# Sums of squared keys as pairs of fp32r products, turns as transpositions, and a rotation's sine on GpSimd, in an eight-core attention and pooling block

## The chip, the cores and the metric

The kernel runs on all 8 cores of one Trainium2 chip. Each core has a TensorE (PE, with PEld for its weight loads), a VectorE (DVE), a ScalarE (ACT), a GpSimd (POOL) and a queue engine (SP) that issues the loads. The metric is the device time, in microseconds, of the slowest core.

## What is computed

The reference, cut to what matters; x is 512 x 2048, w_in 2048 x 6144, and all data are float32:

```python
h = rms_norm(x, norm_w)
q, k, v, g_a, u_p, g_p = split(h @ w_in)           # each 512 x 1024
# 8 heads, each with two query/key halves of 64 and one value of 128
q, k = rms_norm(q, q_norm_w), rms_norm(k, k_norm_w)  # over each 64
q, k = rope_partial(q), rope_partial(k)            # first 16 of 64 turned by cos, sin
p = softmax(q @ k.T / 8)                           # one for each half
a = p[first half] - lam * p[second half]
o = rms_norm(a @ v, subln_w) * (1 - lam_init)
y = (centred_mean(u_p, 2, 4, 8, 16) - u_p) @ w_pool * pool_scale
out = x + concat([o * silu(g_a), y * silu(g_p)]) @ w_out
```

## The kernel before

Each core owns 64 of the 512 rows and computes their output; the keys of all 512 rows are computed on every core. A matrix of float32 goes through TensorE either as it is, in four passes, or as three products in fp32r of a rounded high part and the low part that is left: hi by hi, hi by lo, lo by hi.

`ORDER` is a list of 130 tiles of 512 KB, and TensorE works through it. K0 to K15 are keys tiles, four to a round, each round two heads: 24 fp32r products 128x512 from `xt_hi`, `xt_lo` (x, turned, scaled) and `w_hi`, `w_lo` (the weights). Between keys tiles stand own tiles, in float32: Q (queries), P (pool gate), U (pool, from `d_whole`), G (attention gate), W. After K15 come the rest of G, ten O tiles (output), sixteen V tiles with the products `z_step`, six O and sixteen A tiles. `tasks(n)` puts small jobs behind tile n: `key_sum` (squares of keys summed over 64), `turn` (turns 128x512 by products with the identity), `score`, `attend` (turns the probabilities and combines the two halves by a product with `combine`).

Every engine goes through a list written out by hand, in order. For keys, ScalarE rounds `w_hi` (`split_hi`) and VectorE subtracts (`split_lo`), two tiles deep. A round's keys are then copied from the accumulators (`k_copy`), squared, summed, rotated (`k_partner`, `k_cos`, `k_sin`, `k_rotated`) and split; `k_means` and `k_root` give the inverse root of the mean square, by which `row_max` multiplies the scores. GpSimd scales own rows and then works out `d_whole` in four steps (`pool_rows`), each wanted by four U tiles. SP issues loads in the order of the list; the sixteen tiles from G14 on (`e_raw`) lie where x was, and wait for K15. The names in the rows: `sq` squares, `kn` keys, `rot` shuffled keys, `g` roots, `ps` accumulators.

Of the kernel before, what the change touches and what calls it, by code (L numbers as in the profile page):

```python
# [5 lines left out]
F32 = mybir.dt.float32  # L6
# [30 lines left out]
K_STEPS = 4  # L37

# [56 lines left out]
def out_slot(s):  # L95
# [11 lines left out]
def hybrid_rows(nc, t):  # L107
    with ExitStack() as ctx:
# [48 lines left out]
        g, _ = fixed("g", [P, 2, 2, SEQ])  # L157
# [9 lines left out]
        combine, _ = fixed("combine", [P, 2, OWN])  # L167
        diff, _ = fixed("diff", [P, H, OWN])
        eps_row, eps_at = fixed("eps_row", [P, SEQ])
# [7 lines left out]
        ident_r, _ = fixed("ident_r", [P, P])  # L177
        stack_l, _ = fixed("stack_l", [P, OWN])
# [6 lines left out]
        stack_i = consts[:, C_STACK:C_STACK + OWN]  # L185
# [30 lines left out]
        def scratch(use):  # L216
# [5 lines left out]
        piece_in = [sem(f"piece_in{i}") for i in range(K_STEPS)]  # L222
# [9 lines left out]
        eps_set, ident_scaled = sem("eps_set"), sem("ident_scaled")  # L232
        halo_mean, halo_exped, halo_scaled = sem("halo_mean"), sem("halo_exped"), sem("halo_scaled")
        pool_step = sem("pool_step")
        own_copied, turned, gate_copied = sem("own_copied"), sem("turned"), sem("gate_copied")
# [5 lines left out]
        k_mean, k_rstd = sem("k_mean"), sem("k_rstd")  # L241
        k_ready, k_hi_ready, k_lo_ready = sem("k_ready"), sem("k_hi_ready"), sem("k_lo_ready")
        scored, max_ready, exp_done, combine_ready = (sem("scored"), sem("max_ready"), sem("exp_done"),
                                                      sem("combine_ready"))
# [19 lines left out]
        def raw_landed(n):  # L264

            return raw_in[SLOT[n]], 16 * len([m for m in LOADS[1:LOAD_AT[n] + 1] if SLOT[m] == SLOT[n]])
# [8 lines left out]

        def splits(T):

            return T + K_STEPS

# [3 lines left out]
        def attention(h):  # L283
            return ps[:, scratch(f"a{h}")[0], 0:ST * OWN].rearrange("p (s q) -> p s q", s=ST)
# [7 lines left out]
        def _(pool):  # L292
# [47 lines left out]

            pool.wait_ge(xt_hi_ready, KT)
# [4 lines left out]
            for c in range(KT // D_STEPS):  # L346
                pool_rows(c)

        @block.sync
        def _(sp):  # L350
# [22 lines left out]

            for k in range(K_STEPS):
                load_xt(k)
                cols = slice(k * KCOLS, (k + 1) * KCOLS)
                sp.dma_start(raw[:, 0, cols], t["w_first"][k]).then_inc(piece_in[k], 16)  # L377
            load_tile(at(1))
            for k in range(K_STEPS, KT):
                load_xt(k)  # L380
                if k == 6:
                    load_tile(at(2))
                if k == 9:
                    load_tile(at(3))
# [32 lines left out]
        def _(pe):  # L417
# [10 lines left out]
            def turn(bank, slot, moving):  # L428

                for j in range(ST):  # L430
                    last = mm(ps[:, bank, j * P:(j + 1) * P], stack[:, slot, j * P:(j + 1) * P], moving, True, True)
                return last

            def k_tile(T):
# [4 lines left out]
                for i in range(K_STEPS):  # L439
                    k = quarter * K_STEPS + i  # L440
                    if T == 0:
                        pe.wait_ge(w_hi_ready, i + 1)
                    elif i == 0:
                        pe.wait_ge(w_hi_ready, splits(T))
# [10 lines left out]
                    if T == 0:  # L455
                        pe.wait_ge(w_lo_ready, i + 1)
# [941 lines left out]
```

## Time and profile before

| | |
|---|---|
| median of 3 runs | 288.5 us (288.22 to 313.74) |
| the profiled execution | 287.71 us |
| its span, slowest core | 285.6 us (284.7 to 285.6 over the cores) |
| TensorE busy | 273.2 us, 96% of the span |
| VectorE, GpSimd, ScalarE busy | 157.1, 93.5, 90.8 us |
| moved | 78.88 MB, 276 GB/s over the span |

The span runs from the first to the last instruction of a core; 2.1 us of the execution lie outside it. TensorE's share is a mean over stages, and an instruction counts as busy from its modelled start to its modelled end, while several overlap: a stage's price is read from the starts of consecutive rows.

### The profile page before, as it was taken

How to read it: one execution, taken by the hardware profiler on the slowest of the kernel's cores; microseconds unless marked ns; L12 is line 12 of the kernel's file. 1: busy time of each engine (PE TensorE's matmuls, PEld its weight loads, DVE VectorE, ACT ScalarE, POOL GpSimd, SP SyncE). 2: the span in 40 equal slices, each digit the busy share in tenths (PEclk: the TensorE clock that was granted, in tenths of full speed). 3: DMA queues.
4: the chain of work that ended last, by engine and by line, in shares of the span. 5: the costliest groups of instructions: out<-in, count | busy, mean ns of one | idle time of the engine just before them, and what ended most of it. 6: DMA issues, size and time to landing. Idle time of an engine off the chain costs nothing.

```text
span 285.6 us, 3870 instructions; the slowest of 8 cores (284.7 to 285.6 us)
## 1 busy us (share of the span) xinstructions
PE 273.2 (96%) x1468; PEld 176.7 (62%) x1468; DVE 157.1 (55%) x223; ACT 90.8 (32%) x138; POOL 93.5 (33%) x99
## 2 busy tenths in 40 slices
PE   3789999999999999999999999999999999999995
PEld 2568674664645657776686664435878787776231
DVE  1599775996499798248883007684333333320201
ACT  4798711404341604262522002435311111101100
POOL 3487000699899898019950000000000000000000
PEclk9979999999999999999999999999999999999999
DMA  7999999949999979459996997999999999999501
GB/s 170 310 319 332 310 317 314 311 139 266 304 318 346 309 256 257 180 173 251 328 307 206 298 276 177 303 338 324 334 349 345 310 322 343 338 341 343 206 37 37
DMA packets 23777, 78.88 MB, mean 276 GB/s; under 512 B 2768, under 2 KB 3664, under 8 KB 23760
## 3 DMA queue, kind: packets, MB, share of 16 engines
q1 hardware_dynamic: 23616, 78.63, 86.3%
q8 instruction: 12, 0.20, 0.3%
q14 instruction: 5, 0.04, 0.1%
q10 hardware_dynamic: 144, 0.01, 0.0%
HBM read 78.11 MB, written 0.52 MB: 275 GB/s over the span
## 4 chain that ended last, share of the span: by engine, by line
PE 71%; DVE 14%; DMA 9%; ACT 2%; SPq 1%; issue 1%; DVEq 0%; ACTq 0%
PE ps L419 71%; DMA e_raw<-in_w_tiles 6%; DMA raw<-in_w_tiles 3%; DVE w_lo L943 1%; DVE g L1087 1%; DVE sq L1085 1%; DVE sq L1086 1%; SPq L377 1%; DVE q_lo L1058 1%; SPq L366 1%; DVE rot L1097 1%; DVE small L1115 0%; DVE rot L1090 0%; DVE sq L1076 0%; DVE probs L1112 0%
## 5 line engine op out<-in xcount | busy, mean ns | idle before, releaser
L419 PE MATMUL ps<-xt_hi,w_hi 128*128 128x512 f32 x128 | 42.8, 416 | 5.4 <-ACT w_hi L719 3.3
L419 PE MATMUL ps<-raw,own_h 128*64 128x512 f32 x184 | 42.4, 598 | 0.0
L419 PE MATMUL ps<-xt_lo,w_hi 128*128 128x512 f32 x128 | 40.7, 399 | 0.6 <-DVE xt_lo L954 0.6
L419 PE MATMUL ps<-xt_hi,w_lo 128*128 128x512 f32 x128 | 40.5, 398 | 0.2 <-DVE w_lo L943 0.2
L1166 DVE TENSOR_SCALAR z_st<-ps,vecs 128x512 f32<-128x512 f32 x16 | 12.0, 751 | 38.4 <-PE ps L419 38.4
L419 PEld LDWEIGHTS ps<-xt_hi,w_hi 128*128 128x128 f32 x128 | 24.0, 194 | 14.5 <-issue 5.0
L419 PEld LDWEIGHTS ps<-xt_lo,w_hi 128*128 128x128 f32 x128 | 24.6, 193 | 6.4 <-DVE xt_lo L954 1.0
L419 PEld LDWEIGHTS ps<-xt_hi,w_lo 128*128 128x128 f32 x128 | 24.5, 192 | 6.0 <-DVE w_lo L943 0.7
L419 PE MATMUL ps<-at_hi,xs_hi 128*128 128x512 f32 x64 | 26.0, 406 | 0.0
L419 PEld LDWEIGHTS ps<-raw,own_h 128*64 128x64 f32 x184 | 12.3, 136 | 21.9 <-issue 21.1
L419 PE MATMUL ps<-at_lo,xs_hi 128*128 128x512 f32 x64 | 25.3, 396 | 0.0
L943 DVE TENSOR_TENSOR w_lo<-raw,w_hi 128x1024 fp32r<-128x1024 f32 x15 | 18.9, 1257 | 9.3 <-ACT w_hi L713 8.9
L828 ACT CAST xs_hi<-xs_raw 128x512 fp32r<-128x512 f32 x16 | 9.8, 620 | 40.2 <-PE ps L419 40.0
L300 POOL TENSOR_SCALAR own_h<-xt_raw,vecs 128x64 f32<-128x64 f32 x16 | 15.8, 993 | 11.8 <-DMA xt_raw<-in_x_cols 10.5
L419 PE MATMUL ps<-at_hi,xs_lo 128*128 128x512 f32 x64 | 17.5, 395 | 0.0
L1069 DVE COPY kn<-ps 128x1024 f32<-128x1024 f32 x4 | 4.9, 1223 | 21.5 <-PE ps L419 21.5
L713 ACT CAST w_hi<-raw 128x1024 fp32r<-128x1024 f32 x15 | 15.6, 1038 | 2.5 <-DMA raw<-in_w_tiles 1.8
L419 PE MATMUL ps<-e_raw,gate_t 128*64 128x512 f32 x64 | 15.2, 600 | 0.3 <-DMA e_raw<-in_w_tiles 0.3
L419 PE MATMUL ps<-raw,d_whole 128*64 128x256 f32 x128 | 14.8, 381 | 0.0
L419 PEld LDWEIGHTS ps<-at_hi,xs_hi 128*128 128x128 f32 x64 | 12.0, 188 | 4.4 <-issue 1.8
L954 DVE SCALAR_TENSOR_TENSOR xt_lo<-xt_raw,vecs,xt_hi 128x512 fp32r<-128x512 f32 x16 | 11.9, 754 | 4.3 <-ACT xt_hi L723 4.3
L419 PEld LDWEIGHTS ps<-at_hi,xs_lo 128*128 128x128 f32 x64 | 12.0, 188 | 2.9
(158 smaller groups left out, 402.0 us busy)
## 6 DMA issues: line engine op xcount, KB each, us to landing
raw<-in_w_tiles SPq DMA_DIRECT2D x97, 512.0 KB, 9.8
e_raw<-in_w_tiles SPq DMA_DIRECT2D x32, 512.0 KB, 18.5
xt_raw<-in_x_cols SPq DMA_DIRECT2D x16, 256.0 KB, 7.0
xs_raw<-in_x_slices SPq DMA_DIRECT2D x8, 512.0 KB, 18.9
raw<-in_w_first SPq DMA_DIRECT2D x4, 128.0 KB, 5.5
consts<-in_consts SPq DMA_DIRECT2D x1, 512.0 KB, 12.8
x_own<-in_x_own SPq DMA_DIRECT2D x1, 512.0 KB, 18.2
consts<-in_consts SPq DMA_DIRECT2D x1, 360.0 KB, 8.3
```

The source lines that it names most:

```text
L300: nc.gpsimd.tensor_scalar(own_h[:, k, :], xt_raw[:, k % XT_SLOTS, 0:OWN], nw[:, k:k + 1], None, ALU.mult).then_inc(own_h_ready, 1)
L366: sp.dma_start(xt_raw[:, k % XT_SLOTS, :], t["x_cols"][k]).then_inc(xt_in[k % XT_SLOTS], 16)
L377: sp.dma_start(raw[:, 0, cols], t["w_first"][k]).then_inc(piece_in[k], 16)
L419: return nc.tensor.matmul(dst, lhs, rhs, start=start, stop=stop, skip_group_check=True)
L713: nc.scalar.copy(w_hi[:, T % SPLIT, :], raw_tile(n)).then_inc(w_hi_ready, 1)
L828: nc.scalar.copy(xs_hi[:, k % 2], xs_raw[:, k]).then_inc(xs_hi_ready, 1)
L943: tt(w_lo[:, T % SPLIT, :], raw_tile(at(T)), w_hi[:, T % SPLIT, :].bitcast(F32), ALU.subtract).then_inc(w_lo_ready, 1)
L954: stt(out=xt_lo[:, k, :], in0=xt_raw[:, k % XT_SLOTS, :], scalar=nw[:, k:k + 1], in1=xt_hi[:, k, :].bitcast(F32), op0=ALU.mult, op1=ALU.su ...
L1058: ins = tt(q_lo[rows, :, rows], q_t[rows, :].rearrange("p (h q) -> p h q", h=H), q_hi[rows, :, rows].bitcast(F32), ALU.subtract)
L1069: nc.vector.tensor_copy(kn[:, :, :], ps[:, K_BANK:K_BANK + 2, :]).then_inc(k_copied, 1)
L1085: chain(tt(sq[:, :, :], sq[:, :, :], root, ALU.mult))
L1166: ts(z_st[:, k % Z_SLOTS], turned_bank(Z_BANK[k % 2]), nw[:, k:k + 1], None, ALU.mult).then_inc(z_ready, 1)
```

## The change

Seven edits. (1) `key_sum` takes the squares as a rounded part `g_r` and a rest `sq_r`, two fp32r products with `ones_r`, in place of one in float32; ScalarE gets a rounding (`g_r`) and VectorE a subtraction (`sq_low`) per round, and the sums stand behind the next keys tile: after K5, K8, K12 where they stood ahead of it. (2) `turn` uses TensorE's transposition; the row scale that came with the scaled identity goes into ScalarE's copy. (3) `attend` is eight transpositions for two heads; the probabilities are scaled in full first (`weigh_rows` for `combine_rows`), and VectorE adds the two halves afterwards (`at_read`, two operations a head, ahead of `at_scale`). (4) `k_sin` of rounds 1 to 3 goes to GpSimd, behind `pool_rows` 1, 2 and 3, whose first waits for `tables`. (5) K1 is loaded in four pieces between pieces of x. (6) Lists of VectorE and ScalarE are reordered around this. (7) The constants lose 64 columns.

```diff
             def key_sum(h):
                 bank = take(f"msum{h}")
                 pe.wait_ge(consts_in, 16)
-                pe.wait_ge(k_squared, h // 2 + 1)
-                mm(ps[:, bank, :], pair_ones, sq[:, h % 2, :], True, True).then_inc(k_summed, 1)
+                pe.wait_ge(ones_r_ready, 1)
+                pe.wait_ge(sq_lo_ready, h // 2 + 1)
+                mm(ps[:, bank, :], ones_r[:, :], g_r[:, h // 2 % 2, h % 2, :], True, False)
+                mm(ps[:, bank, :], ones_r[:, :], sq_r[:, h % 2, :], False, True).then_inc(k_summed, 1)
...
             def attend(h):
 
                 bank = take(f"a{h}")
-                pe.wait_ge(combine_ready, h + 1)
-                for b in range(ST):
-                    last = mm(ps[:, bank, b * OWN:(b + 1) * OWN], probs[:, h % 2, b * P:(b + 1) * P],
-                              combine[:, h % 2, :], True, True)
-                last.then_inc(at_done, 1)
+                pe.wait_ge(weights_ready, h + 1)
+                turn(bank, probs[:, h % 2, :]).then_inc(at_done, 1)
...
-                if n == at(4, 5):
+                if n == at(5):
                     key_sum(0)
                     key_sum(1)
...
+            def k_sin(r):
+                pool.wait_ge(k_shuffled, r + 1)
+                tt(rot[:, :, :], rot[:, :, :], sinkw[:, :].unsqueeze(1).to_broadcast([P, 2, SEQ]), ALU.mult
+                   ).then_inc(k_sined, 1)
+
...
+            pool.wait_ge(tables_done, 1)
+            pool_rows(0)
+            pool_rows(1)
+            k_sin(1)
+            pool_rows(2)
+            k_sin(2)
+            pool_rows(3)
+            k_sin(3)
...
+            def at_read(h):
+
+                dve.wait_ge(at_done, h + 1)
+                both = attention(h)
+                chain(nc.vector.tensor_copy(at_scaled_sb[:, :, h, :], both[:, 1]))
+                chain(tt(at_scaled_sb[:, :, h, :], both[:, 0], at_scaled_sb[:, :, h, :], ALU.add))
+                dve.sem_inc(read_out[scratch(f"a{h}")[0]], 1)
...
-            def k_rotated():
+            def k_rotated(r):
+                if r:
+                    dve.wait_ge(k_sined, r)
                 tt(kn[:, :, :], kn[:, :, :], rot[:, :, :], ALU.add).then_inc(k_ready, 1)
```

TensorE behind K4, before: five own tiles, the two sums of round 0, and the first products of K5.

```order
L419 MATMUL ps<-raw,own_h 64x512 x10
L419 MATMUL ps<-sq,consts 128x512 x2
L419 MATMUL ps<-xt_hi,w_hi 128x512 x2
L419 MATMUL ps<-xt_lo,w_hi 128x512 x2
L419 MATMUL ps<-xt_hi,w_lo 128x512 x2
```

TensorE at the end of K5, in the changed kernel.

```order
L435 MATMUL ps<-xt_lo,w_hi 128x512 x2
L435 MATMUL ps<-xt_hi,w_lo 128x512 x2
L435 MATMUL ps<-g_r,ones_r 128x512
L435 MATMUL ps<-sq_r,ones_r 128x512
L435 MATMUL ps<-g_r,ones_r 128x512
L435 MATMUL ps<-sq_r,ones_r 128x512
L435 MATMUL ps<-raw,own_h 64x512 x10
```

The sums moved from ahead of K5 to behind it; the five own tiles that follow, and K6, stand as before.

VectorE in the second round, before: from `k_copy` to the end of the queries' rotation (`q_chain` roots, `q_turned` and `q_rot` queries).

```order
L1069 COPY kn<-ps 128x1024
L1090 STREAM_SHUFFLE rot<-kn 128x1024
L1036 TENSOR_SCALAR q_chain<-ps 128x512
L1094 TENSOR_TENSOR kn<-kn,consts 128x1024
L1097 TENSOR_TENSOR rot<-rot,consts 128x1024
L1030 SCALAR_TENSOR_TENSOR q_rot<-q_rot,q_chain 128x512
L1031 SCALAR_TENSOR_TENSOR q_chain<-q_rot,q_chain 128x512
L1045 TENSOR_TENSOR q_turned<-q_turned,q_chain 128x512
L1046 STREAM_SHUFFLE q_rot<-q_turned 128x512
L1050 TENSOR_TENSOR q_turned<-q_turned,consts 128x512
L1051 TENSOR_TENSOR q_rot<-q_rot,consts 128x512
L1052 TENSOR_TENSOR q_turned<-q_turned,q_rot 128x512
```

VectorE at the same place in the changed kernel.

```order
L1088 COPY kn<-ps 128x1024
L1055 TENSOR_SCALAR q_chain<-ps 128x512
L1119 STREAM_SHUFFLE rot<-kn 128x1024
L1049 SCALAR_TENSOR_TENSOR q_rot<-q_rot,q_chain 128x512
L1050 SCALAR_TENSOR_TENSOR q_chain<-q_rot,q_chain 128x512
L1064 TENSOR_TENSOR q_turned<-q_turned,q_chain 128x512
L1065 STREAM_SHUFFLE q_rot<-q_turned 128x512
L1069 TENSOR_TENSOR q_turned<-q_turned,consts 128x512
L1070 TENSOR_TENSOR q_rot<-q_rot,consts 128x512
L1071 TENSOR_TENSOR q_turned<-q_turned,q_rot 128x512
L1098 TENSOR_TENSOR sq_r<-sq,g_r 128x1024
L1124 TENSOR_TENSOR kn<-kn,consts 128x1024
```

The product with the sine is gone, the one with the cosine stands behind the queries, and the rest of the squares (`sq_r`) is taken between the two.

GpSimd between the second and the third pooling step, before.

```order
L328 TENSOR_TENSOR row_b<-row_b,consts 128x4x2x8
L329 TENSOR_SCALAR row_b<-row_b 128x4x64
L330 TENSOR_TENSOR d_whole<-row_b,row_x 128x4x64
L316 TENSOR_TENSOR row_x<-xt_hi,xt_lo 128x4x8
L317 TENSOR_TENSOR row_x<-xt_hi,xt_lo 128x4x72
```

GpSimd at the same place in the changed kernel.

```order
L336 TENSOR_SCALAR row_b<-row_b 128x4x64
L337 TENSOR_TENSOR d_whole<-row_b,row_x 128x4x64
L350 TENSOR_TENSOR rot<-rot,consts 128x1024
L323 TENSOR_TENSOR row_x<-xt_hi,xt_lo 128x4x8
L324 TENSOR_TENSOR row_x<-xt_hi,xt_lo 128x4x72
```

The sine of round 1, one operation 128x1024, stands between the two steps.

## Rows read from the trace of the kernel before

**Rows 1.** the chain that ended last, in order of time: start us, us, what

```profile
107.43 72.63 PE ps L419 x404
...
180.65 17.69 DMA e_raw<-in_w_tiles
...
198.39 67.14 PE ps L419 x474
```

**Rows 2.** TensorE in order of time, second keys tile: start us, us, instruction, [idle before]

```profile
15.96 1.22 PE L419 MATMUL ps<-xt_lo,w_hi 128*128 128x512 f32 x2 [0.59 <-DVE xt_lo L954]
...
18.68 0.68 PE L419 MATMUL ps<-xt_lo,w_hi 128*128 128x512 f32 x2
```

**Rows 3.** stretches, core 0: us, TensorE busy (count), granted clock, DMA share, GB/s

```profile
16.00:18.00 2.00, 2.00 (x5) 0.50 0.99 232
```

**Rows 4.** ScalarE in order of time: the last piece of x

```profile
29.75 0.72 ACT L723 ACTIVATE xt_hi<-xt_raw,vecs 128x512 fp32r<-128x512 f32 x1 [0.99 <-DMA xt_raw<-in_x_cols]
```

**Rows 5.** TensorE in order of time, first round's end to the seventh keys tile

```profile
33.37 1.94 PE L419 MATMUL ps<-raw,own_h 128*64 128x512 f32 x8
...
47.15 1.98 PE L419 MATMUL ps<-sq,consts 128*128 128x512 f32 x4
...
54.54 4.51 PE L419 MATMUL ps<-raw,own_h 128*64 128x512 f32 x20
...
58.98 0.73 PE L419 MATMUL ps<-xt_hi,w_hi 128*128 128x512 f32 x2
...
60.41 0.73 PE L419 MATMUL ps<-xt_hi,w_lo 128*128 128x512 f32 x2 [0.23 <-DVE w_lo L943]
```

**Rows 6.** VectorE in order of time, first round's mean squares and low part

```profile
48.31 0.69 DVE L1076 SCALAR_TENSOR_TENSOR sq<-ps,eps_row 128x512 f32<-128x512 f32 x1 [2.64 <-PE ps L419]
...
59.13 1.23 DVE L943 TENSOR_TENSOR w_lo<-raw,w_hi 128x1024 fp32r<-128x1024 f32 x1
```

**Rows 7.** TensorE in order of time, from attention of heads 0 and 1

```profile
101.07 1.89 PE L419 MATMUL ps<-combine,probs 128*128 128x64 f32 x16
...
102.89 3.65 PE L419 MATMUL ps<-raw,own_h 128*64 128x512 f32 x16
...
119.79 1.16 PE L419 MATMUL ps<-ident_r,stack 128*128 128x128 f32 x8
...
120.71 0.71 PE L419 MATMUL ps<-xt_hi,w_hi 128*128 128x512 f32 x2
...
126.33 4.54 PE L419 MATMUL ps<-raw,d_whole 128*64 128x256 f32 x40
...
153.21 2.76 PE L419 MATMUL ps<-raw,d_whole 128*64 128x256 f32 x24
...
172.59 1.95 PE L419 MATMUL ps<-raw,diff 128*64 128x256 f32 x16
```

**Rows 8.** stretches, core 0: us, VectorE busy (count), granted clock, DMA share, GB/s

```profile
76.30:116.70 40.40, 35.32 (x48) 1.00 0.90 289
```

**Rows 9.** groups by form: xcount | busy us, mean ns | idle before

```profile
L1097 DVE TENSOR_TENSOR rot<-rot,consts 128x1024 f32<-128x1024 f32 x4 | 6.1, 1525 | 0.1
...
L1127 DVE TENSOR_TENSOR at_scaled_sb<-ps,small 128x256 f32<-128x256 f32 x8 | 3.4, 424 | 3.4 <-PE ps L419 3.1
...
L974 DVE TENSOR_SCALAR consts<-consts,vecs 128x512 f32<-128x512 f32 x1 | 0.5, 481 | 0.0
...
L791 ACT CAST k_hi<-kn 128x1024 fp32r<-128x1024 f32 x4 | 4.2, 1040 | 18.0 <-DVE kn L1100 18.0
```

**Rows 10.** GpSimd in order of time: ends of the pooling steps

```profile
52.48 0.33 POOL L316 TENSOR_TENSOR row_x<-xt_hi,xt_lo 128x32 f32<-128x32 f32 x1 [22.23 <-DVE halo_rstd L1026]
...
94.03 0.25 POOL L316 TENSOR_TENSOR row_x<-xt_hi,xt_lo 128x32 f32<-128x32 f32 x1 [0.18 <-POOL d_whole L330]
...
127.58 0.71 POOL L323 TENSOR_TENSOR row_a<-row_x 128x316 f32<-128x316 f32 x1 [12.69 <-PE ps L419]
...
146.29 0.74 POOL L330 TENSOR_TENSOR d_whole<-row_b,row_x 128x256 f32<-128x256 f32 x1
```

More of the change, by code:

```diff
@@ L221, in hybrid_rows @@
         raw_in = [sem(f"raw_in{i}") for i in range(RAW + E_SLOTS)]
-        piece_in = [sem(f"piece_in{i}") for i in range(K_STEPS)]
+        piece_in = [sem(f"piece_in{i}") for i in range(PIECES)]
         xt_in = [sem(f"xt_in{i}") for i in range(XT_SLOTS)]
@@ L274, in adds_by, with piece @@
             return max(min(3 * k // 5, squares_by(k - 1) - 1), 0)
+        def piece(tiles, i):
+            cols = slice(i % K_STEPS * KCOLS, (i % K_STEPS + 1) * KCOLS)
+            return tiles[:, i // K_STEPS, cols]
         def splits(T):
-            return T + K_STEPS
+            return (T + 1) * K_STEPS if T < 2 else T + PIECES - 1
         def turned_bank(bank):
@@ L372, in load_xs @@
                 sp.dma_start(xs_raw[:, rows], t["x_slices"][i]).then_inc(xs_in[i], 16)
-            for k in range(K_STEPS):
+            for k in range(PIECES):
                 load_xt(k)
[L376 to L380, printed above, removed]
+                sp.dma_start(piece(raw, k), t["w_first"][k]).then_inc(piece_in[k], 16)
                 if k == 6:
                     load_tile(at(2))
+            for k in range(PIECES, KT):
+                load_xt(k)
                 if k == 9:
@@ L747, in copy_own @@
                     act.wait_ge(turned, turns)
-                nc.scalar.copy(stack[:, slot, :], ps[:, bank, :]).then_inc(own_copied, 1)
+                if bank == U_BANK and last > AT["Q", KT - 1]:
+                    nc.scalar.copy(stack[:, slot, :], ps[:, bank, :]).then_inc(own_copied, 1)
+                else:
+                    act.wait_ge(rows_scaled, 1)
+                    nc.scalar.activation(stack[:, slot, :], ps[:, bank, :], ACT.Copy, scale=rstd_of[:, ST:NS]
+                                         ).then_inc(own_copied, 1)
             def root(to, mean, square, done):
@@ L1196, in _ @@
                 add_squares(k)
+            round_ones()
             lam_sums()
-            k_partner()
+            k_partner(0)
+            sq_low(0)
             x_means()
@@ L1209, in _ @@
             k_sin()
-            k_rotated()
+            k_rotated(0)
             k_low(0)
@@ L1222, in _ @@
             q_rotate()
+            sq_low(1)
+            k_cos(1)
             split_lo(9)
             q_low()
-            k_rotated()
             k_means(1)
+            k_rotated(1)
             row_max(0)
             row_max(1)
-            combine_rows(0)
-            combine_rows(1)
+            weigh_rows(0)
+            weigh_rows(1)
             k_low(1)
             split_lo(10)
+            at_read(0)
+            at_read(1)
             k_root(1)
+            row_max(2)
+            row_max(3)
+            weigh_rows(2)
+            weigh_rows(3)
             at_scale(0)
             at_scale(1)
+            split_lo(11)
             at_low(0)
             at_low(1)
-            split_lo(11)
-            row_max(2)
-            row_max(3)
-            combine_rows(2)
-            combine_rows(3)
+            at_read(2)
+            at_read(3)
             at_scale(2)
@@ L1249, in _ @@
             k_copy(2)
-            k_partner()
+            k_partner(2)
+            sq_low(2)
             split_lo(13)
             k_cos(2)
-            k_sin()
-            k_rotated()
+            k_rotated(2)
             k_means(2)
@@ L1260, in _ @@
             row_max(5)
-            combine_rows(4)
-            combine_rows(5)
+            weigh_rows(4)
+            weigh_rows(5)
             split_lo(15)
+            at_read(4)
+            at_read(5)
             at_scale(4)
@@ L1268, in _ @@
             k_copy(3)
-            k_partner()
+            k_partner(3)
+            sq_low(3)
             k_cos(3)
-            k_sin()
             k_means(3)
-            k_rotated()
+            k_rotated(3)
             k_low(3)
@@ L1278, in _ @@
             row_max(7)
-            combine_rows(6)
-            combine_rows(7)
+            weigh_rows(6)
+            weigh_rows(7)
+            at_read(6)
+            at_read(7)
             at_scale(6)
@@ L1377 @@
     shared = {
-        "w_tiles": w_tiles, "w_first": w_tiles[0].reshape(P, K_STEPS, KCOLS).transpose(1, 0, 2),
+        "w_tiles": w_tiles,
+        "w_first": np.concatenate([w_tiles[AT["K", T]].reshape(P, K_STEPS, KCOLS).transpose(1, 0, 2)
+                                                       for T in range(2)]),
         "vecs": vecs, "lam": np.tile(lam[None], (P, 1, 1)),
```

127 lines of the change are left out of this document (64 added, 63 removed).

## The prediction

> **What bounds the kernel now.** I read the chain that ended last first. Two long pieces of it are TensorE alone, from 107.43 for 72.63 us and from 198.39 for 67.14 us; between them stands one load, 17.69 us, that ends at 198.34 [rows 1]. So up to K15 and from V0 on the end is TensorE's, and between the two it is that of the loads: the tiles from G14 on cannot start before K15 has ended, at 172.59 [rows 7], and the last O tile lands 25.75 us after that. TensorE work saved between K15 and 198 therefore shortens nothing; work saved before K15's end or after 198 does. The third thing to see is who stands close behind TensorE. In front of K6's low part it waited for VectorE, 0.23 us [rows 5], and in the second round VectorE is busy for 35.32 of 40.40 us [rows 8]. The change takes work from TensorE and gives VectorE and GpSimd more, so each stretch must be asked whether TensorE still ends last in it.
>
> **Prices.** A keys tile is 126.33 - 120.71 = 5.62 us for 24 fp32r products [rows 7], 0.23 each. From the sums of round 0 to K5's end pass 54.54 - 47.15 = 7.39 us [rows 5]; without K5's 5.62 the two float32 sums cost 1.77. Four fp32r products cost 0.94, so a pair of heads saves 0.83. Attention of two heads costs 102.89 - 101.07 = 1.82, a turn 120.71 - 119.79 = 0.92 [rows 7]. Both are float32 products with two records each, eight records for a turn's four [rows 7]. A transposition is not in this trace: between one record (0.115) and two (0.23, no gain). I take one record, since a transposition moves values and adds up nothing, so a pair of heads saves 0.91 and a turn 0.46. The Trainium skill, in TensorE: Matmul & The Clock Gate, section Terms, says of the transposition mode that it is four times faster for FP32; by it a transposition would come at the low end, and no run here shows it yet. By the high end the sum below would be 1.8 more.
>
> **The start: -0.9.** K1 came as one load; TensorE waited for it and for x, and then did three pairs of products in 18.68 - 15.96 = 2.72 us [rows 2], where a pair at K11's pace is 0.47, since the granted clock was 0.50 there, that is 1.2 instead of 2.4 GHz [rows 3]. In pieces, K1 can start with its first quarter, behind K0. But the first round ends with the last piece of x, whose rounding starts at 29.75 [rows 4]: 0.7 for it, as much for its low part on VectorE, then two pairs of products, 32.1, where the round ended at 33.37 less a switch of 0.1 [rows 5]. So at most 1.1 comes through, if that load is not earlier. Bounds -2.0 (the queue fuller, the load earlier) and -0.3.
>
> **The sums behind K5: +4.6.** This is the largest term. K6's low part is split by VectorE after `k_means`, the x and halo roots, `tables` and the three operations of `k_root`, all of which stand behind the sums in VectorE's list, and the change leaves them there. Before, from the start of the sums (47.15) to the end of that split (59.13 + 1.23 = 60.36) pass 13.2 us [rows 5, 6], and K5 lay inside them as cover. Now K5 stands ahead. The first sum is two records shorter (-0.44), the scaled identity goes, and GpSimd is not beside VectorE during `tables`, so about 12.3 remain. Beside them TensorE has the sums 0.94, five own tiles 58.98 - 54.54 = 4.44, and K6 up to its low part, 60.41 - 58.98 less the wait and the restart, 1.05: 6.4 us. It then stands idle for 5.9 us. From where the sums stood, the low part is reached after 5.62 + 12.3 = 17.9 us instead of 60.41 - 47.15 = 13.26 [rows 5]: 4.6 later, the saved 0.83 counted. Bounds +3.1 (VectorE without GpSimd beside it) and +5.
>
> **The clock after that idle: +1.3.** In the second tile an idle of 0.59 after a longer one was followed by half clock, 2.72 us where 1.4 were due [rows 2, 3]. An idle of nearly 6 us should bring at least this. Bounds 0 and 2.6.
>
> **Turn of the queries: -0.5.** It stands before K7; ScalarE's copy, now with a scale, is there in time. K7 thus ends 4.5 us later than before, at 80.6.
>
> **From K7 to the turn of the pool gate: +2.3.** Before, VectorE's stretch from `k_copy` to the scaling of head 3 took 40.4 us, of which 5.1 idle [rows 8], some 3.2 of it waits, the rest gaps between 48 operations. With more work VectorE ends last everywhere here, so those waits go: 37.2. Added: `sq_low` 1.25 (as the 128x1024 subtraction of rows 6); four `weigh_rows` of 128x512 for `combine_rows` of 128x64, 0 to 0.48 more each [rows 9], I take 1.0 in all; for each of four heads two more passes over 128x256 at 0.42 [rows 9], 3.4. Taken out: the sine, -1.5 [rows 9]. The rounding on ScalarE, 1.04 [rows 9], stands ahead of the queries' root there, and the cosine and sine that filled VectorE's wait for that root are gone from it: 1.9 idle. Two waits for an exponential stay: 1.0. Last, VectorE waits for the sine of GpSimd. GpSimd starts its steps behind `tables`, 57.7 instead of 52.48; two steps took 94.03 - 52.48 = 41.5 us [rows 10], and I take 1.7 less since VectorE idles more: 97.5. The sine is 128x1024: four times the fastest 128x256 row, 4 x 0.74 = 3.0, to four times the mean operation of those steps (41.5 / 38), 4.4; I take 3.0, as VectorE is then waiting. It is done at 100.5, and VectorE wants it 18.7 after K7's end by the same prices for its list up to there, at 99.3: 1.1. The sum is 45.4. With ScalarE's rounding and copy, 1.2, and the turn, 0.5, the turn ends 47.2 after K7, against 120.71 - 76.1 = 44.6 (K7 ended 0.2 ahead of `k_copy`): +2.6; a few operations will be quicker without GpSimd, so I take +2.3. Bounds -0.5 and +4.5. Inside it TensorE idles behind K8, where the sums now wait 2 us for `sq_low`, which stands behind the queries' rotation, before heads 2 and 3, and before the turn; its own savings there, 0.8 + 1.8 + 0.5, go into these waits.
>
> **From K11 to K15: +1.3.** Before, 172.59 - 126.33 = 46.3 [rows 7]. The last pooling step now stands behind the sine of round 2, and that behind `k_copy` and the shuffle, 3.5 after K11. With the sine at 3.7 and the step at 146.29 + 0.74 - 127.58 = 19.45 for sixteen operations and 2.1 for the three ahead of them [rows 10], `d_whole` for U12 is there at 28.7. TensorE would be there at 26.9 - 0.8 - 0.9 = 25.2, since U12 came 153.21 - 126.33 after K11 [rows 7]. From U12 to K15's end remain 19.4 - 0.5. Together 47.6. Bounds -0.4 (GpSimd early, VectorE's weights for heads 4 and 5 last) and +3.
>
> **Behind K15: -0.5.** Sums, turns and attention there save nearly 3 us beside the loads, worth nothing; VectorE's longer list for heads 6 and 7 needs by the same prices about 25 us of the 25.75, so this cover is nearly used up (0 to +1). After V15 the turn of o lies on the path: -0.5.
>
> **The sum.** -0.9 + 4.6 + 1.3 - 0.5 + 2.3 + 1.3 - 0.5 = +7.6 us. The profiled execution took 287.7, so 295.3; the median of the runs is 288.5, and I leave the 0.8 between the two out. The 64 constant columns, the reordered roundings of heads 0 to 3 and the extra rounding on ScalarE, which is idle two thirds of the time, cost nothing elsewhere: their cover is that idleness.
>
> **Rivals.** *TensorE stays last after K7.* If VectorE and GpSimd keep up, TensorE's savings there come through: two pairs of sums, three of attention, two turns, 1.7 + 2.7 + 0.9 = 5.3, instead of +3.6: 286.4, not slower. It decides where VectorE's stretch falls from 47.2 to 41.5 us. Against it are the list in order and 35.32 of 40.40 already busy [rows 8]; for it, that some VectorE operations are slow only beside GpSimd. Chance 0.12. *GpSimd is the bound.* With the sine at 4.4 and the first steps at their old 41.5 us, VectorE waits 3.1 longer, and U12 a further 1.4: 299.8. For it, GpSimd's fast and slow rows differ and VectorE is busier; against, VectorE stands still while it waits. Chance 0.13. *Transpositions are no cheaper than the products.* Turns of queries, gate, pool and o cost 0.46 more each, while attention hides behind VectorE: 297.1. Chance 0.15. By the skill's sentence above this would not be. The forecast keeps 0.60.
>
> **How the numbers follow.** The range takes in the last three cases and the better half of the way to the first: 290.5 to 300. Below 290.5 lies most of the first case, 0.1; above 300 a stall that I have priced too low, 0.08. About 2% is what a measurement of this kernel tells from no change: 282.7 to 294.3. The forecast's lower third and the first case lie inside, 0.24 + 0.12; faster needs the idle before K6 to vanish too, 0.04; slower has 0.60.
>
> **What would show it.** In the profile after: an idle of 5 to 6 us of TensorE before K6's low part, released by VectorE; half clock behind it; a wait of about 2 us for `sq_low` behind K8; VectorE waiting for GpSimd at `k_rotated`; U12 released by GpSimd; a transposition starting 0.11 to 0.12 us after the last; still the load at the end of O. I am wrong if K6's low part is not late, if VectorE's second round takes under 42 us, or if U12 does not wait.

## The result, and the profile of the changed kernel

The changed kernel took 309.63 us (median of 4 runs, 309.20 to 310.39) where 295.3 was predicted. The kernel before took 299.68 in all its runs to then (4, 288.22 to 313.74); the ratio is 1.0754, 95% interval 1.0711 to 1.0797, and it sets the 309 to 311 us of the changed kernel beside the two runs of the kernel before at 288. The time is above the predicted range, 290.5 to 300.

The first view to read is the list of the cores of the profiled execution: us from first to last instruction, and the mean granted clock of TensorE.

```profile
core 0: 306.4 us, clock 0.894
...
core 4: 294.3 us, clock 0.983
core 5: 296.0 us, clock 0.977
core 6: 307.4 us, clock 0.890
core 7: 307.3 us, clock 0.895
```

Six cores took 306 to 307 us; cores 4 and 5 took 294.3 and 296.0, where the predicted time leaves a span of 295.3 - 2.1 = 293.2. What the six have and the two have not is in the clock. First core 6, then core 4, by windows of time (us, TensorE busy, PEld, VectorE, ScalarE, GpSimd, granted clock, DMA share, GB/s):

```profile
69.00:72.00 3.00, 3.00 (x15) 1.89 (x15) 1.79 (x4) 2.00 (x2) 2.84 (x3) 1.00 1.08 259
73.00:100.00 27.00, 26.70 (x100) 15.02 (x98) 16.30 (x17) 8.91 (x12) 24.52 (x29) 0.81 0.85 269
...
200.00:234.00 34.00, 34.00 (x146) 18.67 (x144) 20.66 (x32) 13.08 (x20) 0.00 (x0) 0.81 1.00 340
235.00:260.00 25.00, 25.00 (x177) 20.04 (x178) 8.38 (x12) 3.72 (x6) 0.00 (x0) 1.00 1.01 323
```

```profile
73.00:100.00 27.00, 25.53 (x112) 13.71 (x108) 16.93 (x20) 8.91 (x12) 24.51 (x29) 1.00 0.88 274
...
200.00:234.00 34.00, 33.95 (x199) 23.45 (x196) 18.11 (x32) 11.44 (x19) 0.00 (x0) 1.00 1.01 338
```

From 73 to 234 core 6 worked at a granted clock of 0.81, between the two levels 1.2 GHz (0.50) and 2.4 GHz (1.00) that the kernel before had shown; cores 0 to 3 did so from 15 to 177, with 6 us or less of half clock at 68 to 75 inside. I call this a **stretch**, and a core with a mean clock above 0.95 **clear**. Executions of both kernels differ by whether any pair of cores has a stretch, so the comparisons below are of clear cores. In a later measurement three of eight executions of the same changed kernel had none: 299.75, 300.15 and 300.28 us against 288.01 to 289.54 (six executions) of the kernel before, ratio 1.0385 (1.0343 to 1.0427). So of the 14.3 us between forecast and result, 309.6 - 300.1 = 9.5 are stretches, as far as two measurements can be set side by side, and 300.1 - 295.3 = 4.8 are left at full clock.

The profile of that later measurement is the one that answers to the rows of before. TensorE on its slowest core, 5 (span 298.5), against [rows 5]:

```profile
33.28 1.94 PE L435 MATMUL ps<-raw,own_h 128*64 128x512 f32 x8
...
52.77 0.40 PE L435 MATMUL ps<-g_r,ones_r 128*128 128x512 f32 x1
...
53.80 4.51 PE L435 MATMUL ps<-raw,own_h 128*64 128x512 f32 x20
...
58.24 0.72 PE L435 MATMUL ps<-xt_hi,w_hi 128*128 128x512 f32 x2
...
64.76 1.22 PE L435 MATMUL ps<-xt_hi,w_lo 128*128 128x512 f32 x2 [5.32 <-DVE w_lo L963]
...
70.88 4.51 PE L435 MATMUL ps<-raw,own_h 128*64 128x512 f32 x20
```

The wait before K6's low part is 5.32 us where it was 0.23, released by VectorE. The later part, against [rows 7]:

```profile
95.36 0.76 PE L435 MATMUL ps<-g_r,ones_r 128*128 128x512 f32 x1 [2.90 <-DVE sq_r L1098]
...
122.14 1.29 PE L448 MATMUL ps<-consts,probs 128*128 128x128 f32 x8 [1.23 <-DVE probs L1153]
...
129.31 1.11 PE L448 MATMUL ps<-consts,stack 128*128 128x128 f32 x4 [2.28 <-ACT stack L763]
130.08 1.20 PE L435 MATMUL ps<-xt_hi,w_hi 128*128 128x512 f32 x2
...
136.87 4.54 PE L435 MATMUL ps<-raw,d_whole 128*64 128x256 f32 x40
...
161.60 1.29 PE L448 MATMUL ps<-consts,probs 128*128 128x128 f32 x8 [2.10 <-DVE probs L1153]
...
165.87 3.17 PE L435 MATMUL ps<-raw,d_whole 128*64 128x256 f32 x24
...
185.14 1.95 PE L435 MATMUL ps<-raw,diff 128*64 128x256 f32 x16
```

From K6 to K15 five waits of over 1 us stand where before the longest was 0.9. K11 (130.08 to 136.87) takes 6.8 us where it took 5.62, and the granted clock tells why; windows of the same core:

```profile
65.00:67.00 2.00, 2.00 (x5) 1.59 (x6) 1.97 (x2) 0.00 (x0) 1.84 (x3) 0.50 0.66 203
...
95.00:98.00 3.00, 2.64 (x6) 1.45 (x8) 2.93 (x3) 0.18 (x1) 2.83 (x3) 0.50 0.14 56
130.00:132.00 2.00, 2.00 (x7) 1.61 (x7) 0.00 (x0) 1.44 (x2) 0.00 (x0) 0.50 1.04 297
164.00:166.00 2.00, 2.00 (x8) 0.61 (x6) 1.67 (x5) 0.04 (x1) 0.12 (x1) 0.50 0.19 20
194.00:197.00 3.00, 3.00 (x10) 1.01 (x10) 1.40 (x2) 2.76 (x3) 0.00 (x0) 0.50 1.04 309
```

Half clock, 1.2 GHz, stands behind four of the five waits, not behind that of 1.23, and behind two of 0.97 and 0.87 us ahead of 194: five times, where [rows 3] had it once. It does not follow every wait. On the eight cores of this profile it follows all eight waits of 5.3 us, but 15 of the 23 others of 2 to 3 us. Core 0 waited longer than core 5 for the weights of heads 4 and 5, and kept 2.4 GHz:

```profile
161.59 1.29 PE L448 MATMUL ps<-consts,probs 128*128 128x128 f32 x8 [2.76 <-DVE probs L1153]
```

```profile
163.00:166.00 3.00, 3.00 (x22) 1.42 (x21) 2.64 (x7) 0.06 (x1) 1.11 (x1) 1.00 0.32 93
```

So its price can be read between cores: K11 took 5.64 us on cores 0 and 4, which kept full clock in it, and 6.8 to 7.25 on the six others.

Stage by stage, as means over the eight clear cores of the first profile of the kernel before and of this one, each stage from the start of one TensorE row to that of another (V0 from its first product):

| stage | before | changed | difference | forecast |
|---|---|---|---|---|
| start to the end of the first round | 33.13 | 33.47 | +0.3 | -0.9 |
| to the end of K7 | 42.74 | 48.53 | +5.8 | +5.4 |
| to the end of the pool gate's turn | 44.62 | 47.91 | +3.3 | +2.3 |
| K11 | 5.63 | 6.75 | +1.1 | 0 |
| to the end of K15 | 46.28 | 47.17 | +0.9 | +1.3 |
| to V0 | 26.37 | 27.14 | +0.8 | 0 |
| to the end | 86.37 | 85.79 | -0.6 | -0.5 |
| sum | 285.1 | 296.8 | +11.6 | +7.6 |

### The profile page after: what moved, and what is told of

Read it like the earlier page. It is cut to its first block, busy times and chain, and to the rows that moved or that the text cites. A ratio compares the mean times of both kernels' runs of the same rounds, so it can differ in the third digit from the quotient of the medians.

```text
span 307.4 us, 3813 instructions; the slowest of 8 cores (294.3 to 307.4 us)
## 1 busy us (share of the span) xinstructions
PE 290.1 (94%) x1412; PEld 183.3 (60%) x1412; DVE 172.0 (56%) x242; ACT 95.4 (31%) x145; POOL 97.7 (32%) x102
## 4 chain that ended last, share of the span: by engine, by line
PE 65%; DVE 19%; DMA 5%; ACT 4%; issue 3%; SPq 2%; DVEq 0%; ACTq 0%
PE ps L435 63%; DMA xt_raw<-in_x_cols 5%; DVE w_lo L963 3%; PE ps L448 2%; DVE sq_r L1098 1%; DVE sq L1105 1%; SPq L394 1%; SPq L384 1%; DVE g L1116 1%; DVE kn L1124 1%; DVE probs L1144 1%; DVE sq L1115 1%; DVE sq L1114 1%; DVE kn L1088 1%; DVE small L1147 1%
## 5 line engine op out<-in xcount | busy, mean ns | idle before, releaser
L435 PE MATMUL ps<-xt_hi,w_hi 128*128 128x512 f32 x128 | 45.5, 440 | 4.8 <-ACT w_hi L730 4.3
L435 PE MATMUL ps<-xt_hi,w_lo 128*128 128x512 f32 x128 | 44.3, 431 | 5.3 <-DVE w_lo L963 5.3
L435 PE MATMUL ps<-raw,own_h 128*64 128x512 f32 x184 | 48.6, 674 | 0.0
L435 PE MATMUL ps<-xt_lo,w_hi 128*128 128x512 f32 x128 | 43.9, 427 | 0.6 <-DVE xt_lo L973 0.6
L435 PEld LDWEIGHTS ps<-xt_hi,w_hi 128*128 128x128 f32 x128 | 26.2, 215 | 15.7 <-ACT w_hi L730 5.6
L435 PEld LDWEIGHTS ps<-xt_hi,w_lo 128*128 128x128 f32 x128 | 27.1, 213 | 11.7 <-DVE w_lo L963 6.1
L350 POOL TENSOR_TENSOR rot<-rot,consts 128x1024 f32<-128x1024 f32 x3 | 7.8, 2614 | 48.9 <-DVE rot L1119 48.7
L307 POOL TENSOR_SCALAR own_h<-xt_raw,vecs 128x64 f32<-128x64 f32 x16 | 13.3, 840 | 15.0 <-DMA xt_raw<-in_x_cols 14.0
L435 PE MATMUL ps<-raw,d_whole 128*64 128x256 f32 x128 | 17.9, 439 | 0.0
L435 PEld LDWEIGHTS ps<-raw,d_whole 128*64 128x64 f32 x128 | 10.1, 156 | 8.0 <-issue 2.7
```

Of the source, the lines that this page charges most:

```text
L307: nc.gpsimd.tensor_scalar(own_h[:, k, :], xt_raw[:, k % XT_SLOTS, 0:OWN], nw[:, k:k + 1], None, ALU.mult).then_inc(own_h_ready, 1)
L350: tt(rot[:, :, :], rot[:, :, :], sinkw[:, :].unsqueeze(1).to_broadcast([P, 2, SEQ]), ALU.mult).then_inc(k_sined, 1)
L435: return nc.tensor.matmul(dst, lhs, rhs, start=start, stop=stop, skip_group_check=True)
```

## The experiments

Of each kernel below the table gives the mean span of its clear cores (count), that of the kernel before beside it on the same chip, and how many cores of all executions had a stretch. Over executions the standard error of such a mean is 0.1 to 0.4 us.

| kernel | clear cores | before | difference | with a stretch; before |
|---|---|---|---|---|
| changed, again | 297.3 (40) | 286.2 (52) | +11.1 | 24 of 64; 36 of 88 |
| changed, another chip | 296.5 (52) | 285.3 (76) | +11.2 | 12 of 64; 12 of 88 |
| before, again | 286.0 (40) | 286.2 (52) | -0.1 | 24 of 64; 36 of 88 |
| changed, sums ahead of K5 | 291.7 (32) | 286.2 (52) | +5.5 | 16 of 48; 36 of 88 |
| before, K1 in pieces | 287.0 (22) | 286.2 (52) | +0.8 | 26 of 48; 36 of 88 |
| before, turns | 284.0 (72) | 286.4 (94) | -2.4 | 32 of 104; 42 of 136 |
| sums ahead, attention by products | 291.0 (46) | 286.4 (94) | +4.6 | 2 of 48; 42 of 136 |
| sums ahead, sine on VectorE | 290.0 (24) | 286.4 (94) | +3.6 | 24 of 48; 42 of 136 |
| changed, three parts undone | 288.5 (38) | 285.3 (76) | +3.2 | 26 of 64; 12 of 88 |
| before, turns, sums of rounds 0 and 2 | 286.1 (36) | 285.3 (76) | +0.7 | 12 of 48; 12 of 88 |
| before, turns, sums of round 0 | 282.5 (30) | 285.5 (28) | -2.9 | 26 of 56; 60 of 88 |
| before, sums behind K5 | 293.6 (26) | 285.5 (28) | +8.2 | 14 of 40; 60 of 88 |
| turns, sums of round 0, no wait | 283.4 (26) | 285.2 (58) | -1.8 | 30 of 56; 30 of 88 |
| before, VectorE's order | 285.7 (32) | 285.2 (58) | +0.6 | 32 of 64; 30 of 88 |

**Does the change bring the stretches?** Both kernels again, unchanged; the last of the three is the one whose profile is shown above.

> The changed kernel once more, unchanged. In its first profile six cores worked for 161 to 162 us at a granted clock of 0.81 and took 306 to 307 us; cores 4 and 5 did not and took 294.3 and 296.0. Theory A: that stretch comes upon any kernel of this kind, in some executions, and the change has no part in it; then the kernel before shows as many executions near 311 as this one shows near 309.5, and the others stand at 296 to 298 and 288.5. Theory B: the change brings it, since TensorE now stands idle for 5 us before K6's low part and all cores start again together; then this kernel takes 309 to 310 in nearly every execution, and the kernel before 288.5 in most.

> The kernel before once more, unchanged, to have clock and span of each core of its executions. Theory A: about as many executions as of the changed kernel have cores at a mean clock near 0.89, and these take 310 to 314 us. Theory B: few have, and most take 288.5 with all cores above 0.99.

> The changed kernel once more, unchanged, for a second sample of executions, on another chip if it comes to that. If the stretch at 0.81 belongs to the executions and not to the change, the pairs of cores that have it are about as many as of the kernel before beside it, and an execution in which no core has it takes 298 to 300; if the change brings it, nearly every pair has it, as in the first measurement (19 of 20).

Theory B falls in both measurements. On one chip 24 of 64 cores of the changed kernel had a stretch and 60 of 152 of the kernel before; on another 12 of 64 and 12 of 88. The kernel before shows the same level for about as long; core 0 of its profile here, span 308.7 beside 285.9 on core 4:

```profile
100.00:107.00 7.00, 6.96 (x40) 4.03 (x38) 6.74 (x5) 1.07 (x2) 6.59 (x6) 1.00 0.77 252
108.00:266.00 158.00, 158.00 (x802) 108.16 (x804) 68.45 (x96) 40.08 (x60) 24.06 (x25) 0.81 0.85 265
267.00:280.00 13.00, 13.00 (x81) 10.21 (x81) 3.54 (x5) 1.24 (x2) 0.00 (x0) 1.00 1.01 334
```

The share differs between measurements: the kernel before had a stretch on 12 of 88 to 60 of 88 cores. The first measurement of the changed kernel, with 38 of 40, lies above all of these, and the kernel before had 2 of its 4 runs near 312 there; attention by products, below, lies under them with 2 of 48. Why the shares differ so is not shown.

**The sums behind K5**, from both sides.

```diff
-                if n == at(5):
+                if n == at(4, 5):
                     key_sum(0)
                     key_sum(1)
```

> The changed kernel with the key sums of heads 0 and 1 put back ahead of K5, nothing else. By the forecast's own terms the idle before K6's low part (5.3 us in the changed kernel's trace) falls to under 1 us and the half clock behind it goes: 4.4 and 1.9 us less, so 290 to 292 where the changed kernel takes 296 to 298. If instead VectorE's stretch behind K7 sets the end by itself, half of it or more comes back there and the gain is under 3 us. On the clock, theory A expects stretches at 0.81 as often as in the changed kernel; theory B clearly fewer.

Clear cores fell from +11.1 to +5.5, so the move cost 5.6 with its half clock. The kernel before with the reverse of that line and nothing else:

> The kernel before with the two float32 key sums of heads 0 and 1 moved behind K5, one line and nothing else. By the forecast's terms K6's low part waits 5.6 us longer than before since the list of VectorE behind the sums now has no K5 beside it, and the half clock behind that idle costs 1.9, so K7 ends 7 us later; some of it comes back where VectorE was late anyway (0.6 and 0.9 behind K8 and K9): clear cores 5.5 to 7 above the kernel before. If fp32r pairs and not the order brought the idle, nothing changes.

```profile
65.67 1.22 PE L419 MATMUL ps<-xt_hi,w_lo 128*128 128x512 f32 x2 [5.71 <-DVE w_lo L943]
```

```profile
65.00:71.00 6.00, 5.33 (x13) 4.16 (x14) 5.18 (x4) 0.72 (x1) 5.67 (x5) 0.50 0.63 161
```

A wait of 5.71 and 6 us of half clock by one line, +8.2 in all: above the 5.5 to 7 expected, since nothing came back behind K7. It is the order that does it, and up to the end of K7 it costs the same from both sides, as means over the clear cores of the profiles: 48.53 - 41.22 = 7.3 us in the changed kernel, 50.24 - 42.74 = 7.5 in the kernel before. In the changed kernel 1.2 comes back by the turn of the pool gate (49.11 with the sums ahead, 47.91 behind), where TensorE waits for VectorE anyway; in the kernel before that stage is 0.6 longer.

**K1 in pieces**, alone in the kernel before.

```diff
-            for k in range(K_STEPS):
+            for k in range(PIECES):
                 load_xt(k)
-                cols = slice(k * KCOLS, (k + 1) * KCOLS)
-                sp.dma_start(raw[:, 0, cols], t["w_first"][k]).then_inc(piece_in[k], 16)
-            load_tile(at(1))
...
+                sp.dma_start(piece(raw, k), t["w_first"][k]).then_inc(piece_in[k], 16)
```

> The kernel before with K1 loaded and split in four pieces as in the changed kernel, nothing else. On an undisturbed core of the changed kernel the first round ended at 32.90 instead of 33.37, so 0.5 us less than the kernel before, 288.0; the forecast's term was 0.9 (0.3 to 2.0). If the load of the halves in between is delayed, 0. On the clock: if a denser start brings the stretch at 0.81 (on cores 0 to 3 of the changed kernel it began at 15 to 17 us), it comes here as in the changed kernel, at 310; by theory B it does not.

Slower by 0.8, not faster. The rounding of the last piece of x starts 0.8 us later (31.2 against 30.4, means over the eight cores); ScalarE on core 4 with K1 in pieces, and in the kernel before:

```profile
31.32 0.72 ACT L726 ACTIVATE xt_hi<-xt_raw,vecs 128x512 fp32r<-128x512 f32 x1 [0.87 <-DMA xt_raw<-in_x_cols]
```

```profile
30.29 0.73 ACT L723 ACTIVATE xt_hi<-xt_raw,vecs 128x512 fp32r<-128x512 f32 x1 [1.15 <-DMA xt_raw<-in_x_cols]
```

In the first 36 us more small packets stand beside less data (first line: K1 in pieces; second: kernel before); that they are the cause is not shown:

```profile
DMA packets 4999, 9.85 MB, mean 274 GB/s; under 512 B 675, under 2 KB 1827, under 8 KB 4998
```

```profile
DMA packets 4622, 10.06 MB, mean 279 GB/s; under 512 B 632, under 2 KB 1272, under 8 KB 4621
```

**The turns** alone.

```diff
-                    last = mm(ps[:, bank, j * P:(j + 1) * P], stack[:, slot, j * P:(j + 1) * P], moving, True, True)
+                    cols = slice(j * P, (j + 1) * P)
+                    last = nc.tensor.transpose(ps[:, bank, cols], blocks[:, cols], ident)
```

> The kernel before with the six turns as transpositions (ScalarE's copy carries the row scale), nothing else. In the changed kernel's trace four of them start 0.10 us apart where the two-record products took 0.23, so a turn saves 0.5. Those of the queries, of the pool gate and of o stand on the path: 1.5 us less on cores at full clock, 284.6 against 286.1; the other three lie beside loads. If a transposition is followed by a restart of TensorE or the copy with a scale is late, 0; if transpositions weigh on the clock, half-clock stretches stand behind them.

Measured -2.4 on clear cores, and 0.9956 (0.9921 to 0.9992) in device time. A turn is four records in 0.41 us:

```profile
119.13 0.66 PE L431 MATMUL ps<-consts,stack 128*128 128x128 f32 x4
119.54 0.70 PE L418 MATMUL ps<-xt_hi,w_hi 128*128 128x512 f32 x2
```

More than the 1.5 expected, since four turns lie on the path and not three. By the stages of the clear cores in the profile the time falls by 0.4 up to the end of K7 (turn of the queries), 0.5 up to K11 (pool gate), 0.5 from K11 to K15 (the pooling turn ahead of K15) and 0.6 behind V0 (o).

**Attention by products again**, the sums ahead of K5.

```diff
-                turn(bank, probs[:, h % 2, :]).then_inc(at_done, 1)
+                for b in range(ST):
+                    last = mm(ps[:, bank, b * OWN:(b + 1) * OWN], probs[:, h % 2, b * P:(b + 1) * P],
+                              combine[:, h % 2, :], True, True)
+                last.then_inc(at_done, 1)
...
-            at_read(2)
-            at_read(3)
```

> The changed kernel with the sums of heads 0 and 1 ahead of K5 and the attention of a head by float32 products with the scaled stack again, so without VectorE's two passes over 128x256 per head and without its 128x512 weighing. If VectorE is what ends last between K7 and the turn of the pool gate, its list there is about 4.4 us shorter; the waits for weights (3.5 to 4.5 us with the sums ahead) go, TensorE gets 0.9 per pair of heads back, and clear cores go from 291.7 to about 288.5. If GpSimd's sine or the wait for the sums' low part behind K8 sets the pace, they stay at 291 or above.

Only 0.9 less (+5.5 to +4.6). Behind K7 it gained 3 us, but gave 2.4 back at heads 4 and 5, where TensorE waited as long as ever and seven of the eight cores then showed half clock, five of them for 6 us (core 3):

```profile
152.64 2.89 PE L438 MATMUL ps<-combine,probs 128*128 128x64 f32 x16 [2.50 <-DVE combine L1160]
```

```profile
154.00:160.00 6.00, 6.00 (x22) 3.04 (x23) 2.31 (x5) 0.81 (x2) 1.38 (x1) 0.50 0.24 72
```

Core 1 had the same wait (2.53) and no half clock behind it, and took 47.8 us from K11 to the end of K15 where core 3 took 51.0.

**The sine back on VectorE**, the sums ahead of K5.

```diff
             def k_rotated(r):
-                if r:
-                    dve.wait_ge(k_sined, r)
...
             k_cos(2)
+            k_sin()
             k_rotated(2)
```

> The changed kernel with the sums of heads 0 and 1 ahead of K5 and the sine of the rotation on VectorE again in every round, GpSimd's pooling steps in a row from their old start. If VectorE's list is the bound behind K7, it is 1.5 us longer there and 0.7 of waiting for GpSimd goes: clear cores from 291.7 to 292.5. If GpSimd is the bound or its sharing with VectorE costs more than the sine, they fall to 290.5.

1.9 less, so the second theory holds: the sine on GpSimd costs more than the 1.23 to 1.5 us of the product. The edit also lets the pooling steps start without waiting for `tables`, as they did before; the two are not separated. With the sine on GpSimd VectorE stood 1.75 us before the rotation's sum (core 4 of the kernel with the sums ahead); with its own it did not (core 0 of this one).

```profile
97.02 1.26 DVE L1132 TENSOR_TENSOR kn<-kn,rot 128x1024 f32<-128x1024 f32 x1 [1.75 <-POOL rot L350]
```

```profile
96.34 1.77 DVE L1119 TENSOR_TENSOR kn<-kn,rot 128x1024 f32<-128x1024 f32 x1
```

**Three parts undone** (sums ahead, sine on VectorE, K1 whole; the diffs above together).

> The changed kernel with three of its parts undone: sums of heads 0 and 1 ahead of K5, sine on VectorE, K1 in one load. It keeps the pairs of fp32r products (those of later rounds behind the next keys tile), the transposed attention and the turns. If the four causes are the start (0.9), the idle before K6 with its half clock (5.5), GpSimd's sine (2.0) and the rest, clear cores take 288 to 289 where the kernel before takes 286: what then remains is the wait for the sums' low part behind K8 and for the weights, less what the turns save. If the parts hide each other, they stay at 290.

+3.2 remains, as expected. Undone one after the other, the order gave 5.6, the sine 1.9 and K1 0.4, which with the 3.2 make the 11.1. In this profile 2.7 lie between K7 and the turn of the pool gate (47.28 us against 44.62), alike on all six clear cores: two of them had half clock there and took no longer, since TensorE's wait before the turn was then 0.23 us and not 1.9. Another 1.2 lie between K11 and K15, with the wait for the weights of heads 4 and 5. One core took 285.9, but its first round ended at 31.66, 1.5 ahead of the mean. How the 3.2 divide between the pairs of the later rounds and the transposed attention is not separated.

**Better versions.** First, the turns and the pairs of rounds 0 and 2.

```diff
+                if h // 2 in (0, 2):
...
+                    mm(ps[:, bank, :], ones_r[:, :], g_r[:, 0, h % 2, :], True, False)
+                    mm(ps[:, bank, :], ones_r[:, :], sq_r[:, h % 2, :], False, True).then_inc(k_summed, 1)
```

> The kernel before with the six turns as transpositions, and the key sums of rounds 0 and 2 alone as pairs of fp32r products where they stood (ahead of K5 and of K12); in round 2 ScalarE squares straight into the rounded tile and VectorE squares for itself, so that the low part is there when K12 is due. Two pairs of sums save 0.8 us each if VectorE is in time: clear cores at 282.5 where the kernel with the turns alone had 284.0. If VectorE is late in round 2, or K6's low part does not move with the sums, 284.0 or more.

It missed: VectorE was late in round 2, and TensorE waited 2.09 us for the weights of heads 4 and 5. On three of the four clear cores half clock followed (K11 to the end of K15: 49.6 us); core 0 had the same wait without it (47.9).

```profile
150.03 2.39 PE L422 MATMUL ps<-combine,probs 128*128 128x64 f32 x16 [2.09 <-DVE combine L1153]
```

Then round 0 alone, `if h // 2 == 0`.

> The kernel before with the six turns as transpositions and, of the key sums, only those of round 0 as a pair of fp32r products, ahead of K5 where they stood; rounds 1 to 3 keep the float32 product, so VectorE and ScalarE get no more work in rounds 1 to 3. The pair of heads saves 0.8 us of TensorE there, and VectorE, which waits for the sums, starts its list to K6's low part 0.4 to 0.8 earlier: clear cores 0.5 under those with the turns alone, 2.9 under the kernel before (283.3 against 286.2). If K6's low part does not move, 2.4 under it.

-2.9, as expected, and 0.9890 (0.9855 to 0.9924) in device time: the version that beats both kernels, by about 1%.

**What begins a stretch?** In all 24 cores with a stretch in profiles of the kernel before and of its near versions it began between 105 and 109 us, in or behind TensorE's wait of 0.9 us ahead of the scores of heads 2 and 3. (In the changed kernel and its versions it began elsewhere: at 15 to 17, 27, 73, 95, 122, 163 and 189.) Two kernels take that wait away, one from the best version, one from the kernel before:

```diff
+            k_means(1)
             k_rotated()
-            k_means(1)
...
-            k_root(1)
             at_scale(0)
             at_scale(1)
+            k_root(1)
+            row_max(2)
+            row_max(3)
             at_low(0)
             at_low(1)
             split_lo(11)
-            row_max(2)
-            row_max(3)
             combine_rows(2)
```

> The kernel before with the turns as transpositions, round 0's sums as a pair of fp32r products, and a new order of VectorE's list in round 2: the copies of attention that free the accumulators stand ahead of the roots, the mean squares ahead of the rotation's sum, the maxima of heads 2 and 3 ahead of the low parts. TensorE's waits of 0.6 and 0.9 us ahead of the scores of heads 0 to 3 go, so clear cores stand 1.4 us lower than without it, 4.3 below the kernel before. Theory W, a wait of TensorE brings the stretch at 0.81: no core has one that begins near 105 us, and most executions take 284 to 286. Theory R, it comes at random or from the load: as many cores have one as in the kernel before.

> The kernel before with that order of VectorE's list and nothing else. Clear cores 1.4 us below the kernel before. Theory W: the stretch that begins between 105 and 109 us is gone, and most executions take 287 where the kernel before takes 310. Theory R: the share of cores with a stretch is as in the kernel before, wherever it begins.

Theory W falls. The wait is gone and no stretch in the two profiles begins at 105, but 30 of 56 and 32 of 64 cores have one all the same, and in the profiles all ten begin at 26 to 28 us, with TensorE busy but for 0.07 us at most in the 9 us up to 28 (core 4 of the first):

```profile
20.00:26.00 6.00, 6.00 (x27) 4.65 (x26) 6.00 (x9) 5.14 (x9) 4.97 (x5) 1.00 1.02 307
27.00:100.00 73.00, 73.00 (x274) 43.01 (x274) 54.59 (x74) 22.75 (x33) 43.07 (x47) 0.81 0.88 275
```

Nor did clear cores gain what was expected, -1.8 for -4.3 and +0.6 for -1.4: the wait moved to the weights of heads 2 and 3 (1.7 us in the first kernel, 1.3 in the second).

## Why the prediction was wrong, step by step

**The step that failed** is the clock. The forecast took one level as its base ("The profiled execution took 287.7, so 295.3") and had one term for the clock, "The clock after that idle: +1.3", for half clock behind one wait. A clock of 0.81 it put at nothing, without a reason, though its own starting figures held a run at 313.74. The stretches are 9.5 of the 14.3 us missed. The kernel before has them too, so a forecast could have named the two levels at which either kernel runs; it priced one. Of the other 4.8 us, 1.3 lie in the base (the six executions of the kernel before at full clock had a median of 289.0, where the forecast started from 287.7) and 3.5 in the sum: +7.6 was forecast, +11.1 to +11.6 measured.

- **The clock after that idle, +1.3.** Behind K6's wait half clock held 2 to 6 us on all cores; on core 5 K6 took 70.88 - 64.76 = 6.12 from its low part, where it was 65.17 - 60.41 = 4.76 before: 1.4 there, 1.9 as the mean of the eight cores, 2.7 on core 0. What was missed is that the other waits, priced by their length alone, can bring half clock too: K11 +1.1, and up to 1.7 from K11 to K15 on cores 4 and 5.
- **The start, -0.9.** Wrong in sign and outside its bounds (-2.0 to -0.3): +0.3 in the stage table, +0.8 for the edit alone. The step took the load of the last piece of x to come no later; with K1 in pieces its rounding started 0.8 us later.
- **The sums behind K5, +4.6.** Right in mechanism and size: a wait of 5.32 us (forecast 5.9) released by VectorE's split. With its half clock and the turn of the queries the stage gave +5.8 against +5.4.
- **Turn of the queries and of o, -0.5 each.** Right: 0.41 us a turn, 0.10 a transposition. The Trainium skill (TensorE: Matmul & The Clock Gate, section Terms) calls the transposition mode four times faster for FP32; against the two-record product's 0.23 [rows 7] it is 2.2 times here, and the measurement decides.
- **From K7 to the turn of the pool gate, +2.3.** +3.3. The waits stand where they were put: 2.90 for the rest of the squares (2 said), 2.28 before the turn, and VectorE 0.70 for GpSimd (1.1 said). The difference of 1 us arises in VectorE's list ahead of the rest of the squares. In the first repeat of the changed kernel three clear cores waited 1.5 to 1.6 us there, with VectorE's list at 45.3 to 45.4 us and the stage at 47.0 to 47.1, where 45.4 and 47.2 were forecast; three waited 2.4 to 2.6, with 46.2 to 46.4 and 47.9 to 48.1, and these alone had half clock behind K8. Operations of the queries' rotation took longer there, here on core 0, then on core 5; that GpSimd beside them is the cause is not shown. The sine of GpSimd took 2.59 (3.0 said), yet moving it cost 1.9, more than this step allowed.

```profile
91.12 0.69 DVE L1069 TENSOR_TENSOR q_turned<-q_turned,consts 128x512 f32<-128x512 f32 x1
```

```profile
91.10 1.26 DVE L1069 TENSOR_TENSOR q_turned<-q_turned,consts 128x512 f32<-128x512 f32 x1
```

- **From K11 to K15, +1.3.** The size is near (+0.9) by luck, as the cause was another: U12 did not wait, one of the signs by which the prediction called itself wrong. `d_whole` was there at 164.1 and U12 came at 165.87. TensorE waited 2.10 us for the weights of heads 4 and 5, which the step had put at its lower bound. GpSimd's last piece for U12, core 5:

```profile
162.91 1.21 POOL L337 TENSOR_TENSOR d_whole<-row_b,row_x 128x256 f32<-128x256 f32 x1
```

- **Behind K15, -0.5.** The cover was more than used up: on core 5 the chain of waits there holds no load, but VectorE's rest of the squares (188.75, 2.61 us) and TensorE at half clock. +0.8 to V0, then -0.6.

Of the rivals, "GpSimd is the bound" gave 299.8, and 300.1 was measured at full clock; that is a coincidence, as its mechanism, a longer wait of VectorE and U12 waiting on GpSimd, did not come. "TensorE stays last" and "no cheaper" are excluded by the waits and by 0.10 us.

## What to carry to other kernels

A job moved behind another tile takes its whole dependent list with it: look for the engine that must answer next, and what covers it now. Price a new wait of TensorE at its length, and ask for half clock behind it: here it followed every wait of over 5 us and about two of three of 2 to 3 us, and where it held some 3 us and TensorE ended last it cost 1.2 to 1.7 us more. Before a few per cent are predicted or compared, read the clock of every core of every run, and forecast against cores at full clock.

## What the hardware showed

The clock at 0.81 came upon cores 0 and 1, 2 and 3, 4 and 5, 6 and 7 together, and an execution that had it showed it on one pair to all four. Where a profile shows its beginning and its end inside the program, it lasted 157 to 162 us, and then the clock rose while TensorE went on without a gap (core 6: to 234, then 1.00). Some cores had spans of 321 to 329 us at a mean clock of 0.81 to 0.85, where most cores with a stretch had 0.88 to 0.93; none of these stands in a profile. The Trainium skill (TensorE: Matmul & The Clock Gate, section Seeing it yourself) tells of a limiter that takes the whole die to 13/16 of the clock and holds it while the load lasts. The level agrees, 0.81; the die does not (cores 4 and 5 were at 1.00 beside 6 and 7), nor the end, and the measurement decides.

A stretch costs a core of the kernel before 308.6 - 285.9 = 22.7 us, and one of the changed kernel 312.3 - 297.3 = 15.0 (medians of the same chip, without the spans above 320). That fits with TensorE waiting for other engines in the changed kernel: K6's wait was 4.14 us on cores at 0.81 and 5.32 on clear ones. What begins a stretch stays open.
